# Pads of 32 and 64 bytes between the SBUF buffers of a two-layer fp32 encoder

## The edit

A helper `pad` takes a buffer that nothing reads or writes. One of 64 bytes per partition stands ahead of `w_hi`, another of 64 bytes behind `q_scale`; on the right, one of 32 bytes ahead of `ada_raw` and one of 64 bytes behind `c_act`. No instruction is added or removed. `w_hi` and `w_lo` move from byte 0 to byte 64 within 128, and so do the small buffers behind them (`const` to `q_scale`, shifted by 64 bytes); the left buffers behind the second pad shift by 128 bytes in all and keep their place within 128; the right operands behind the last pad shift by 96 bytes, `ada_raw` to `c_act` by 32.

```diff
+        def pad(stack, name, words, side="left"):
+            sb(stack, "pad_" + name, [P, words], side=side)
+
...
         w_raw = [sb(root, f"w_raw{i}", [P, 2048]) for i in range(2)]
+        pad(root, "weights", 16)
         w_hi = [sb(root, f"w_hi{i}", [P, 2048], F32R) for i in range(2)]
         w_lo = [sb(root, f"w_lo{i}", [P, 2048], F32R) for i in range(2)]
...
+        pad(ada_stack, "top", 8, side="right")
         ada_pair = sb(ada_stack, "ada_raw", [P, 2, KD, 256], side="right")
         ada_both = sb(ada_stack, "ada_acc", [P, 2, 256], side="right")
...
         ada_sum = sb(ada_stack, "ada_sum", [P, 4], side="right")
         ada_summed = sem("ada_summed")
         c_act = sb(ada_stack, "c_act", [P, KD], side="right")
+        pad(ada_stack, "operands_right", 16, side="right")
...
         q_scale = sb(root, "q_scale", [P, 2, TT])
+        pad(root, "operands", 16)
```

## What the kernel has to compute

```python
for i in range(DEPTH):                       # DEPTH = 2
    mod = c_act @ ada_w[i] + ada_b[i]        # shift, scale and gate of both halves
    h = rms_norm(x, sandwich_g[i, 0]) * (1 + sc_m) + sh_m
    y = mla_mixer(h, ...) if i % 2 == 0 else gdn_mixer(h, ...)
    x = x + gt_m * rms_norm(y, sandwich_g[i, 1])
    h = rms_norm(x, sandwich_g[i, 2]) * (1 + sc_f) + sh_f
    y = jnp.square(jax.nn.relu(h @ ffn_w1[i])) @ ffn_w2[i]
    x = x + gt_f * rms_norm(y, sandwich_g[i, 3])
return x
```

## Baseline

| | |
|---|---|
| median of 3 runs | 1445.63 us (1443.0 to 1460.81) |
| span of the profiled execution | 1440.3 us |
| TensorE matmul busy | 1345.8 us, 93% |
| TensorE weight load busy | 1101.2 us, 76% |
| VectorE busy | 802.7 us, 56% |
| ScalarE busy | 548.3 us, 38% |
| GpSimd busy | 101.0 us, 7% |
| TensorE on the chain that ended last | 72% of the span |
| mean granted TensorE clock | 0.977 of full speed |

### Its profile

The page is one execution under the profiler, slowest core; times in us unless marked ns, Lnnn a source line. Parts: engine busy times, 40 slices in busy tenths (PEclk is TensorE's granted clock), DMA queues, the critical chain, the costliest instruction groups (busy, mean ns, idle before and its releaser), DMA issues.

```text
span 1440.3 us, 16649 instructions
## 1 busy us (share of the span) xinstructions
PE 1345.8 (93%) x6703; PEld 1101.2 (76%) x6703; DVE 802.7 (56%) x1185; ACT 548.3 (38%) x805; POOL 101.0 (7%) x89
## 2 busy tenths in 40 slices
PE   2897888889999999998999999999799999999998
PEld 2676556778888888887788888888677888888886
DVE  5965566477757577557566774332564434343343
ACT  5465344363223232236667521132454224132241
POOL 0321000010000000003001320002010000000002
PEclk9898899999999999999999999999999999999999
DMA  8545112505655556540423223013112323314121
GB/s 266 163 137 188 59 59 90 174 30 182 220 178 176 179 179 216 179 130 30 146 74 93 62 73 96 30 59 118 59 59 88 122 79 114 95 60 145 59 88 59
DMA packets 150760, 166.11 MB, mean 115 GB/s; under 512 B 22670, under 2 KB 125212, under 8 KB 150428
## 3 DMA queue, kind: packets, MB, share of 16 engines
q1 hardware_dynamic: 148508, 164.92, 35.6%
q10 hardware_dynamic: 2176, 0.13, 0.1%
HBM read 157.96 MB, written 7.08 MB: 115 GB/s over the span
## 4 chain that ended last, share of the span: by engine, by line
PE 72%; DVE 4%; ACT 2%; issue 2%; DMA 1%; POOL 0%; ACTq 0%; POOLq 0%; SPq 0%; DVEq 0%
PE bank L180 22%; PE bank L182 21%; PE bank L181 21%; PE bank L1697 1%; PE bank L1668 1%; PE bank L1695 1%; DVE w_lo L175 1%; PE bank L1603 1%; DMA lt<-ke_kept 1%; PE bank L1671 0%; PE bank L359 0%; DVE y L2037 0%; PE bank L1700 0%; PE bank L1742 0%; PE bank L1741 0%
## 5 line engine op out<-in xcount | busy, mean ns | idle before, releaser
L175 DVE TENSOR_TENSOR w_lo<-w_raw,w_hi 128x2048 fp32r<-128x2048 f32 (+2 forms) x75 | 166.3, 2219 | 96.9 <-ACT w_hi L170 96.8
L180 PE MATMUL bank<-h_hi,w_lo 128*128 128x512 f32 (+1 forms) x464 | 188.0, 405 | 11.8 <-DVE h_lo L624 6.6
L170 ACT ACTIVATE w_hi<-w_raw 128x2048 fp32r<-128x2048 f32 (+2 forms) x75 | 138.1, 1844 | 152.9 <-PE bank L182 103.8
L182 PE MATMUL bank<-h_hi,w_hi 128*128 128x512 f32 (+1 forms) x464 | 177.3, 382 | 0.0
L181 PE MATMUL bank<-h_lo,w_hi 128*128 128x512 f32 (+1 forms) x464 | 177.1, 382 | 0.0
L1333 ACT ACTIVATE mlp_relu<-bank 128x512 f32<-128x512 f32 x64 | 38.3, 598 | 290.3 <-PE bank L182 290.3
L180 PE MATMUL bank<-w_hi,mlp_u_lo 128*128 128x512 f32 x336 | 132.7, 395 | 0.0
L182 PE MATMUL bank<-w_hi,mlp_u_hi 128*128 128x512 f32 x336 | 131.6, 392 | 0.0
L181 PE MATMUL bank<-w_lo,mlp_u_hi 128*128 128x512 f32 x336 | 130.9, 390 | 0.0
L1379 DVE TENSOR_TENSOR mlp_usq<-mlp_relu 128x512 f32<-128x512 f32 x64 | 44.2, 691 | 133.7 <-ACT mlp_relu L1333 133.7
L180 PEld LDWEIGHTS bank<-h_hi,w_lo 128*128 128x128 f32 x464 | 88.9, 192 | 27.1 <-DVE h_lo L617 7.0
(11 more groups left out here) (396 smaller groups left out, 2705.2 us busy)
## 6 DMA issues: line engine op xcount, KB each, us to landing
w_raw<-in_ffn_w SPq DMA_DIRECT2D x64, 1024.0 KB, 5.4
ada_raw<-in_ada_w SPq DMA_DIRECT2D x44, 1024.0 KB, 7.8
w_raw<-in_gdn_w_in SPq DMA_DIRECT2D x16, 1024.0 KB, 5.7
w_raw<-in_mla_w_o SPq DMA_DIRECT2D x4, 1024.0 KB, 6.8
w_raw<-in_gdn_w_o SPq DMA_DIRECT2D x4, 1024.0 KB, 5.0
w_raw<-in_mla_w_in SPq DMA_DIRECT2D x4, 640.0 KB, 7.3
x<-in_x SPq DMA_DIRECT2D x4, 512.0 KB, 6.6
v_tok<-in_ada_w SPq DMA_DIRECT2D x2, 1024.0 KB, 10.6
```

The lines of the kernel that those rows point to most:

```text
L170: act.activation(hi_of(n)[:, 0:size[n]], w_raw[n % 2][:, 0:size[n]], ACT.Copy).then_inc(w_hi_ready, 1)
L175: dve.tensor_tensor(lo_of(n)[:, 0:size[n]], w_raw[n % 2][:, 0:size[n]], hi_of(n)[:, 0:size[n]].bitcast(F32), ALU.subtract).then_inc(w_lo_r ...
L180: pe.matmul(ps, s_lo, m_hi, start=first, stop=False)
L182: return pe.matmul(ps, s_hi, m_hi, start=False, stop=last)
```

## Timing with the edit

The edit saved 0.53% of the run time.

The changed kernel takes 1436.31 us (median; 1433.31 to 1453.65), the kernel before 1445.78 us (1442.44 to 1463.83): a ratio of 0.9947, 95% interval [0.9921, 0.9973]. It is faster by 0.5% (the ratio is one of means; between the medians lie 9.5 us, 0.7%). The time lies within the stated 1419 to 1440 us, but by the ratio the gain is about half of the forecast 1.1%.

A forecast was written before the change was run, and what follows sets the result against it. The prediction took TensorE to set the time where the change acts. Its terms, 10.6 us, 2 us and 3 us, together about 16 us, led from 1445.6 to about 1430 us, 8 times in 10 between 1419 and 1440 us.

The forecast's parts named there:

- The comparison it rested on: First MLP before the change: matmuls past the third weight buffer 226.7 ns each, past weights at byte 0 233.0 ns.
- 2 us for the down-products: 3 x 336 down-products, with moving weights at byte 0, last 390 ns; estimated to win 2 ns each, 2 us.
- What it took for the cause: Weights at byte 0 cost about 6.3 ns a matmul against the third buffer at byte 64, like h and u.
- The attention's term: Some 540 attention products and 190 in the delta rule's output product win 6.3 ns: up to 4.6 us, say 3 left.
- The count of 1680: 3 x (400 + 160) matmuls past weights at byte 0 each win 6.3 ns, 10.6 us.
- The way to the other side: Shifted constants, small buffers or weights slow short fp32 products or chunk rounding by more than is won; time near 1452 us.

## Looking back

### Why the gain was about half of what was predicted

**The step that failed.** The forecast added up 15.6 us of quicker matmuls and had no term for TensorE's clock. Between the two profiled executions, the gaps at full clock in both (a gap runs from the start of one matmul to the start of the next) became 11.25 us shorter, and those with half clock in either became 6.87 us longer. The clock is the larger part of what is missing; the smaller is that two terms of the sum were counted too high, so that 11.25 us and not 15.6 were won at full clock. Of the 6.87 us, 2.8 are shown to be the clock's answer to two waits of TensorE, by a run that filled them; the others lie in stretches of half clock that differ from one execution to the next, and that the change causes them isn't shown. At one mean clock the kernels lie further apart than their medians: measured together, executions at a clock of 0.969 to 0.970 took 1435.3 to 1438.4 us with the pads and 1449.5 to 1450.7 us without, some 13 us.

**What made the kernel faster.** The moving and the stationary operand of a one-pass matmul now stand at the same place within 256 bytes in the two MLPs (byte 192; before, `w` stood at 128 and `h` and `u` at 64), and a 512-column matmul with `w` starts every 226.5 ns in place of 233.0 (up-products, `w` stationary) and every 226.7 in place of 228.8 (down-products, `w` moving). The MLPs went from 391.85 to 387.35 us and from 370.16 to 365.18 us, 9.5 us together. With the pads on the left alone the kernel took 1435.73 us, with those on the right alone 1443.46 us: the left ones are the gain.

**The comparison it rested on held.** The prediction read the new pace from a third weight buffer that already stood well, 6.3 ns a matmul better, and counted 1680 up-products and input products. For the MLPs that was right in size: 1056 of the 1680 lie there, 6.7 us by its rate, and with 2 us for the down-products it comes to 8.7 us; 9.5 us were measured.

**What it took for the cause was wrong.** It read the place within 128 bytes, byte 64 against byte 0, as the cause. With `w` shifted by 128 bytes more, still at byte 64 within 128, the MLP matmuls went back to 233.0 ns and the kernel to 1446.81 us (1447.63 without pads in that round). That the forecast of the MLPs held all the same is luck: the pads that the change chose happen to make the place within 256 the same, too. What the rows of before showed was that the third buffer, `h` and `u` stood at the same place within 256.

**The attention's term was mis-sized.** The prediction let the products with an operand on the right side, and the output product of the delta rule, win the same 6.3 ns, 3 us of its sum. With the change the operands on the right stand at byte 64 within 256 and `w` at byte 192, and the attention's output product still ran at 232.2 ns. Away from half clock, the attention gained 0.4 us. The output product of the delta rule, whose operands do stand at the same place, has `w` moving like the down-products and gained 1.7 ns a matmul (230.7 to 229.0), not 6.3; the stage around it gained 1.1 us at full clock, and 0.3 to 1.2 us in the other profiles with the left pads. With the right operands shifted by 128 bytes more, the same attention product ran at 226.7 ns.

**The count of 1680 hid a stage that behaves otherwise.** The row with 400 matmuls mixes the first MLP with the input products of the delta rule. There, the mean of 605 gaps within one kind of product, at full clock and without a wait, went from 249.3 to 246.2 ns, 3.0 ns and not 6.3, so the 624 matmuls gave some 1.9 us where 3.9 us were counted. The traces show where the rest stays: 98 of the 113 runs of such matmuls are of three or six, broken by short fp32 products. The first gap of a run stays near 318 ns (318.6 before, 317.0 after), the next ten go from 233.1 to 230.6 ns on average, and only from the twelfth matmul on does the changed kernel start one about every 227 ns. One run of 24, before and then after, at its second, twelfth and last matmul:

```profile
724.28 0.39 PE L181 MATMUL bank<-h_lo,w_hi 128*128 128x512 f32 x1
...
726.61 0.39 PE L182 MATMUL bank<-h_hi,w_hi 128*128 128x512 f32 x1
...
729.41 0.39 PE L182 MATMUL bank<-h_hi,w_hi 128*128 128x512 f32 x1
```

```profile
724.14 0.39 PE L185 MATMUL bank<-h_lo,w_hi 128*128 128x512 f32 x1
...
726.45 0.39 PE L186 MATMUL bank<-h_hi,w_hi 128*128 128x512 f32 x1
...
729.17 0.39 PE L186 MATMUL bank<-h_hi,w_hi 128*128 128x512 f32 x1
```

That is 232.8 and 233.3 ns a gap before, 230.8 and 226.7 ns after. Why the pace needs a start wasn't tried.

**A term was missing: the clock.** Between the first MLP and the delta rule TensorE stands still for 2.4 to 2.5 us and then for 3.24 us, before as after, but with the change the granted clock falls to half (1.2 GHz of 2.4) at each of the two waits, and this edge takes 20.24 us in place of 17.23. Both profiles of the changed kernel and those of its variants with `w` at full pace have this, those of the kernel before and of the right pads alone do not; with `w` shifted by 128 bytes more the edge takes 18.91 us, about half of the loss. With TensorE kept busy through the waits, the clock stayed full and the edge took 17.48 us. The length of the waits doesn't decide it: one of 2.48 us lost the clock and one of 2.44 us didn't, but 3.24 us lost it in one kernel and kept it in the other. What differs is when the first wait begins, counted from the clock's last rise: 353.7 and 353.8 us later in the two profiles that kept the clock, 349.3 to 349.6 us in the four that lost it at both waits, 355.2 us in the one that lost it once. So the loss may come from where the shorter MLP happens to put the wait, and not from the quicker matmuls as such; this wasn't tried, and what makes the clock fall stays open. The Trainium skill has (page "TensorE: Matmul & The Clock Gate", section "What's actually happening") that the throttled state is the default and activity releases it; the run with TensorE kept busy agrees, its clock reading 1.00 at the edge against 0.89.

**The sum.** Forecast: 8.7 us in the MLPs, 3.9 in the input products of the delta rule, 3 in the attention and the output product, 15.6 us together. In the two profiled executions: 9.5 us in the MLPs, minus 3.0 at the edge, minus 2.1 in start, attention, delta rule and output product together (half-clock stretches there included, which differ from one execution to the next), so 4.4 us; by the medians of all executions, 9.5 us. That the medians give just what the MLPs won is chance.

**The way to the other side** that the prediction named, slower short fp32 products or slower rounding of the weights by the shift, didn't come: the two largest groups of short products last 275 and 264 ns in both kernels, the rest of a weight chunk takes 2220 ns on VectorE against 2219, and its rounding 1848 ns on ScalarE against 1844.

**Whether it is the two reads that collide** is not shown. The Trainium skill has (page "TensorE: Matmul & The Clock Gate", section "Step-by-step: what each phase is for") that moving operand and weight loads come through two independent read ports of SBUF, and that loading the next weights takes no read bandwidth from the running matmul. By that, the relative place of the two shouldn't matter; here it moves the pace from 226.7 to 233.0 ns, and the measurement decides.

### What to carry to other kernels

A pace gap between two buffers in the same stretch of a trace is worth chasing by start-to-start times, but one buffer that runs well shows only that its pair of operands stands well: vary both places, and the distance between them, before naming the rule. Of the places tried here, the two operands of a 512-column fp32r matmul stand best at the same place within 256 bytes, the right end of SBUF included, and the gain comes in long runs of such matmuls. And a saving on TensorE is to be checked at the next wait: look at the granted clock behind it, and if it fell, fill the wait, which gave 2.8 us here. Where the clock varies from execution to execution, compare executions of equal mean clock, too, or gaps at full clock, before judging a forecast by the medians.

### What the runs showed that was not expected

- In long runs, equal places within 256 bytes are enough, whichever of the two tried it is: 226.7 ns with both at byte 192 (the third buffer and `h` with all pads) and with both at byte 64 (`w` and `h_mla` with `w` shifted further); with one at 64 and the other at 192, 232.2 and 233.0 ns; with `w` at 128 and the other at 64, 233.0 ns with `w` stationary and 228.8 with `w` moving.
- For 256 columns the same place is no gain: between the first MLP and the delta rule such matmuls start every 118 ns before and every 120 ns after (medians).
- Waits of the same length had different ends: full clock behind 2.44 and 3.24 us in the kernel before, half clock at 2.48 and 3.24 us in the changed one. 24 matmuls whose results nobody reads took 2.8 us off the edge.
